# Latent attention of a decoder step: one transfer per cache page, earlier loads of the second pair of batches, and another order of scores, turns and values

### What does this kernel compute?

```python
c_past = cache_ckv[page_table].reshape(bd, past_len, KV_LORA)      # 8 samples x 1024 x 256
kr_past = cache_krope[page_table].reshape(bd, past_len, QK_ROPE)   # 8 samples x 1024 x 32
...
def mla_attend(q_lat, q_rope, segments, w_uv):
    scores = []
    for c, kr, mask in segments:
        s = (jnp.einsum('bqhc,bkc->bhqk', q_lat, c, preferred_element_type=jnp.float32)
             + jnp.einsum('bqhr,bkr->bhqk', q_rope, kr, preferred_element_type=jnp.float32)) * SOFTMAX_SCALE
        if mask is not None:
            s = jnp.where(mask, s, NEG_INF)
        scores.append(s)
    p = jax.nn.softmax(jnp.concatenate(scores, axis=-1), axis=-1)
    o_lat, off = [], 0
    for c, _, _ in segments:
        tk = c.shape[1]
        o_lat.append(jnp.einsum('bhqk,bkc->bqhc', p[..., off:off + tk].astype(c.dtype), c))
        off += tk
    return jnp.einsum('bqhc,chv->bqhv', sum(o_lat), w_uv)
...
            op = mla_prompt_attention(ql_p, qr_p, pos_p, c_p, kr_p, w_uv)
            ql_d, qr_d = mla_queries(rmsnorm(hd, ln_mix[l]), pos_d, *qw)
            od = mla_attend(ql_d, qr_d, [(c_past, kr_past, None), (c_d, kr_d, mask_new)], w_uv)
```

### What does the change do?

SyncE loads a page as one transfer of all 128 rows by 640 words (320 KB) in place of two, so that the zero rows under the rotary keys are moved too. Batches 2 and 3 are loaded ahead of the tiles of `w_uq`, in place of ahead of `w_o`. In the prompt's rounds TensorE makes the scores of round d + 2 first, then turns round d, then multiplies by the values of round d - 1; for that `PT` has four buffers, and ScalarE waits for values of two rounds back. VectorE's program is as it was.

```diff
--- before.py
+++ after.py
@@ -240,7 +240,7 @@
         pages = at("pages", M4 + 4288, [1, DB * NPAGES], I32)
         assert M4 + 4480 <= RAW
         PP = [at(f"PP{b}", HL + 512 * b, [P, 512]) for b in range(4)]
-        PT = [at(f"PT{b}", HL + 2048 + 512 * b, [P, 512]) for b in range(2)]
+        PT = [at(f"PT{b}", HL + 2048 + 512 * b, [P, 512]) for b in range(4)]
         COS = at("COS", KON + 2304, [P, TOK])
         SIN = at("SIN", KON + 2592, [P, TOK])
         QROT = at("QROT", KON + 2880, [P, TOK])
@@ -329,14 +329,13 @@
                         sp.wait_ge(pv_done, DUOS + (b - 4) // 2 + 1)
                     for j, number in enumerate(numbers):
                         page = a["pool"][bass.ds(number, 1)].rearrange("a p f -> (a p) f")
-                        sp.dma_start(pg[x][:, j, 0:2 * LAT], page[:, 0:2 * LAT]).then_inc(page_in[x], 16)
-                        sp.dma_start(pg[x][0:ROPE, j, 2 * LAT:], page[0:ROPE, 2 * LAT:]).then_inc(page_in[x], 16)
+                        sp.dma_start(pg[x][:, j, :], page).then_inc(page_in[x], 16)
 
                 if phase == "w_dq":
                     sp.wait_ge(table_in, 16)
                     load_pages(0)
                     load_pages(1)
-                if phase == "w_o":
+                if phase == "w_uq":
                     load_pages(2)
                     load_pages(3)
                 for s in range(SLOTS):
@@ -659,17 +658,19 @@
                         for par in range(2):
                             h, k = heads[par][i], i * (qb + 1) + kb
                             mm = pe.matmul(ps[6 + d % 2][VH * par:VH * par + VH, i * P:(i + 1) * P],
-                                           VV[:, kb, h * VH:(h + 1) * VH], PT[par][:, k * P:(k + 1) * P],
+                                           VV[:, kb, h * VH:(h + 1) * VH], PT[2 * (d % 2) + par][:, k * P:(k + 1) * P],
                                            start=kb == 0, stop=kb == qb)
                 mm.then_inc(pv_done, 1)
 
             d_scores(0)
             d_scores(1)
             for d in range(DUOS):
-                d_turn(d)
                 if d + 2 < DUOS:
                     d_scores(d + 2)
-                d_values(d)
+                d_turn(d)
+                if d >= 1:
+                    d_values(d - 1)
+            d_values(DUOS - 1)
 
 
             pe.wait_ge(qs_ready, 1)
@@ -677,7 +678,7 @@
             def s_scores(j):
                 bk = 3 * (j % 2)
                 for par in range(2):
-                    pe.wait_ge(page_in[(2 * j + par) % 4], 16 * 2 * NPAGES * (j // 2 + 1))
+                    pe.wait_ge(page_in[(2 * j + par) % 4], 16 * NPAGES * (j // 2 + 1))
                 if j >= 2:
                     pe.wait_ge(p_exp, 2 * DUOS + j - 1)
                 elif j == 0:
@@ -1017,9 +1018,9 @@
             def d_turn(d):
                 for par in range(2):
                     act.wait_ge(pt_done, 2 * d + par + 1)
-                    if d >= 1:
-                        act.wait_ge(pv_done, d)
-                    act.activation(PT[par][:], ps[4 + par][:], ACT.Copy).then_inc(pt_ready, 1)
+                    if d >= 2:
+                        act.wait_ge(pv_done, d - 1)
+                    act.activation(PT[2 * (d % 2) + par][:], ps[4 + par][:], ACT.Copy).then_inc(pt_ready, 1)
 
             d_exp(0)
             d_exp(1)
```

### What does the profiler show before the change?

One profiled execution on the slowest core, in us unless ns is written; L12 is line 12 of the kernel. 1 busy time (PEld: TensorE's weight loads), 2 busy tenths in 40 slices (PEclk: granted clock), 3 DMA queues, 4 the chain that ended last, 5 costly groups with the idle time before them and its releaser, 6 DMA issues.

```text
span 2183.8 us, 40887 instructions
## 1 busy us (share of the span) xinstructions
PE 2033.7 (93%) x12978; PEld 1805.2 (83%) x12978; DVE 1402.5 (64%) x3221; ACT 973.9 (45%) x1971; POOL 895.4 (41%) x736
## 2 busy tenths in 40 slices
PE   7989999999999999998964398999999999999997
PEld 5769999999998888886751167999999998888886
DVE  5432995777768878873141102599577776887886
ACT  2535556444445555551130114555644445555554
POOL 0036998666652212200000006698866663221220
PEclk9999999999999999998977588999999999999999
DMA  4333555444469978866322214455544448987883
GB/s 158 104 135 126 189 185 180 144 138 144 135 229 312 315 260 299 289 228 220 107 70 82 82 61 143 136 186 184 171 141 143 135 144 279 314 309 255 301 287 122
DMA packets 120486, 406.36 MB, mean 186 GB/s; under 512 B 15682, under 2 KB 18914, under 8 KB 119394
## 3 DMA queue, kind: packets, MB, share of 16 engines
q1 hardware_dynamic: 97824, 330.61, 43.9%
q0 software_dynamic: 18432, 67.12, 10.6%
q10 hardware_dynamic: 4162, 7.82, 1.0%
HBM read 403.70 MB, written 1.66 MB: 186 GB/s over the span
## 4 chain that ended last, share of the span: by engine, by line
PE 62%; issue 22%; POOL 13%; DMA 1%; DVE 1%; ACTq 0%; POOLq 0%; ACT 0%; DVEq 0%
PE ps L520 32%; POOL lo L1534 13%; PE ps L429 7%; PE ps L430 7%; PE ps L428 7%; PE ps L496 5%; PE ps L608 1%; PE ps L399 1%; PE ps L568 1%; DMA wg<-in_wg 0%; PE ps L374 0%; PE ps L594 0%; POOLq L1533 0%; PE ps L586 0%; DVE RT L1090 0%
## 5 line engine op out<-in xcount | busy, mean ns | idle before, releaser
L800 ACT ACTIVATE hi<-raw 128x512 fp32r<-128x512 f32 x1088 | 653.8, 624 | 491.4 <-PE ps L430 491.3
L1534 POOL TENSOR_TENSOR lo<-raw,hi 128x512 fp32r<-128x512 f32 x576 | 742.8, 1293 | 235.5 <-ACT hi L800 192.3
L428 PE MATMUL ps<-XH,hi 128*128 128x256 f32 (+1 forms) x2304 | 663.7, 288 | 21.6 <-POOL lo L1534 19.7
L429 PE MATMUL ps<-XL,hi 128*128 128x256 f32 (+1 forms) x2304 | 658.7, 286 | 0.0
L430 PE MATMUL ps<-XH,lo 128*128 128x256 f32 (+1 forms) x2304 | 654.9, 284 | 0.0
L428 PEld LDWEIGHTS ps<-XH,hi 128*128 128x128 f32 x2304 | 440.4, 191 | 24.7 <-POOL lo L1534 11.4
L429 PEld LDWEIGHTS ps<-XL,hi 128*128 128x128 f32 x2304 | 439.0, 191 | 0.0
L430 PEld LDWEIGHTS ps<-XH,lo 128*128 128x128 f32 x2304 | 434.8, 189 | 0.0
L520 PE MATMUL ps<-hi,WH 128*128 128x512 f32 x1024 | 398.3, 389 | 0.0
L520 PE MATMUL ps<-hi,WL 128*128 128x512 f32 x1024 | 398.3, 389 | 0.0
L520 PE MATMUL ps<-lo,WH 128*128 128x512 f32 x1024 | 398.3, 389 | 0.0
(11 more groups left out here) (251 smaller groups left out, 2033.0 us busy)
## 6 DMA issues: line engine op xcount, KB each, us to landing
raw<-in_stream SPq DMA_DIRECT2D x592, 512.0 KB, 3.5
pg<-in_pool SPq DMA_DIRECT2D x64, 256.0 KB, 2.9
SK<-in_sk ACTq DMA_DIRECT2D x2, 1024.0 KB, 6.5
X<-in_x SPq DMA_DIRECT2D x1, 1152.0 KB, 5.4
out_y<-X SPq DMA_DIRECT2D x1, 1152.0 KB, 4.2
wg<-in_wg ACTq DMA_DIRECT2D x1, 1024.0 KB, 10.2
rows<-in_u_rows,SE POOLq DMA_INDIRECT x64, 5.5
rows<-in_v_rows,SE POOLq DMA_INDIRECT x64, 6.4
```

Source lines behind the costliest of these rows:

```text
L428: pe.matmul(ps[s][:, 0:n], h, XH[:, c, 0:n], start=c == 0, stop=False)
L429: pe.matmul(ps[s][:, 0:n], h, XL[:, c, 0:n], start=False, stop=False)
L800: act.activation(hi[k % 4][:], raw[s][:, half * HALF:(half + 1) * HALF], ACT.Copy)\
L1534: pool.tensor_tensor(lo[k % 4][:], raw[k // 2][:, half], hi[k % 4][:].bitcast(F32), ALU.subtract)\
```

### How long did it take before?

| what | before |
|---|---|
| time, median of 3 runs | 2183.59 us (2179.98 to 2185.76) |
| profiled execution: its own time, its span | 2185.58 us, 2183.8 us |
| busy share of the span: TensorE, VectorE, ScalarE, GpSimd | 93%, 64%, 45%, 41% |
| mean granted TensorE clock | 0.962 |
| page transfers (first kind: 256.0 KB each, second kind: 16.0 KB) | 64 of each, all from SyncE |

### What happened to the run time?

Run time went down by 1.2%.

| | before | after |
|---|---|---|
| time, median | 2183.72 us (4 runs, 2179.98 to 2185.76) | 2157.14 us (4 runs, 2151.47 to 2158.67) |
| ratio, 95% interval | | 0.9875 (0.9853 to 0.9898) |
| profiled execution: span, mean granted clock | 2183.8 us, 0.962 | 2156.0 us, 0.967 |

The change makes the kernel 26.6 us faster, 1.2%. The two profiled executions differ by 27.8 us, and marks of TensorE's timeline split them: the first matmul on the shared keys (`XNK`), the first prompt scores, the first scores on pages, and the first tile of `w_o`.

The account below looks back on a forecast made before the run. Both changed places were taken as bound by waits, not TensorE's work: 13 us from the rounds, 9 from two refills and 1 from `w_dq` tiles make 23 us off 2183.6. Predicted 2160 us, between 2150 and 2168.

Parts of the forecast that it names:

- The rounds: Prompt's rounds: scores first run while VectorE normalises; 5.8 us a round for about 8.2, 13 us in all with the drain.
- values a round late no longer wait for ScalarE's copies: Prompt's rounds: delaying values by a round removes their wait for ScalarE's copies; no size of its own, within the 13 us.
- The refills: Page buffer refills stopping TensorE about 24 us: half the issues save about 4.5 us each, 9 us for two.
- the rate of 287 GB/s: Page transfers in a refill: 258 GB/s at a share of 0.90 suggests some 287; 2.62 MB take 9.1 us a batch.
- The tiles of `w_dq`: Weight tiles of `w_dq`: they come sooner, for a gain of 1 us.
- batches 2 and 3 gain nothing themselves: Earlier load of page batches 2 and 3: they land long before use, so no gain of their own.
- The strongest way to no gain: Pages at only about 240 GB/s, refills still 24 us, rounds still 8 us: time stays 2184 us; chance of same 0.04.

### Why was the prediction right, and where its terms were off?

The main cause is the place of the scores in TensorE's program. VectorE normalises round d + 1 only behind the maximum of round d + 2 (its program order: normalise d, maximum of d + 2, normalise d + 1). Before, the scores of round d + 2 stood behind the turn of round d, which itself waits for VectorE; each round ran turn, scores, maximum, normalise in sequence. With scores ahead of the turn alone, and nothing else changed, the stretch of the prompt's rounds (from the first scores to the first scores on pages) went from 51.73 to 37.46 us; with the whole order it is 36.43 us, and 35.91 us with the whole change. The second cause is the number of issues for the pages: one transfer per page alone cut each stop of TensorE for a refill of the page buffers from about 24 to 19.0 us. On one chip the order alone took 16.3 us off (2185.57 to 2169.28 us) and one transfer per page alone 10.8 us (to 2174.75 us); their sum, 27.1 us, accounts for the 26.6 us of the whole change, though the second of the two is a median of runs that spread over 15 us.

The forecast was a gain of 23 us, to 2160 us; measured are 26.6 us, and 2157.14 us. By term:

- The rounds, forecast to gain about 13 us, gained 15.8 us. The mechanism held, the size was low. The prediction took TensorE's busy time at the clock of before, 5.8 us a round, as the floor. But with shorter gaps the granted clock rose: over the whole stretch the mean went from 0.76 to 0.85, and TensorE's busy time for the same 273 matmuls listed from 35.29 to 29.16 us, beside an idle time that fell from 16.4 to 6.8 us. On TensorE's timeline some 6 of the 15.8 us are thus its own work, done faster, and the rest are waits. Rounds reached 4.4 us, and there VectorE was the limit, with 17.16 of 18 us busy, not TensorE. That the clock came with the order and not with the pages is shown by the changes one at a time: order alone 30.20 us busy at 0.83, one transfer alone 34.01 us at 0.79. After the change the clock was 1.00 (the level of 2.4 GHz) in the middle of the rounds, where TensorE was busy 15.27 of 18 us, and 0.62, most of it at the level of 1.2 GHz, in the last 9 us, behind waits of 1.3 and 2.2 us; before, it was 0.79 over 33 us in which TensorE was busy 23.03 us. The page TensorE: Matmul & The Clock Gate of the Trainium skill (Part 1: The HAM clock gate) says that "the default state is throttled, and activity releases the throttle"; these traces agree.
- That values a round late no longer wait for ScalarE's copies was forecast as a part of the gain: this step missed as a cause of its own. Values a round late alone left the stretch at 51.70 us, since the scores already covered the copies: before, TensorE waited for them in the last two rounds alone, 2.0 us. Only once scores stood ahead did it have waits to remove in the four rounds ahead of those, of 0.74 to 0.98 us each, and about 1 us in all (37.46 to 36.43 us, one trace of each).
- The refills, forecast to fall by 4.5 us each and 9 us for two, fell by 4.8 and 4.4 us, 9.2 us. They went as forecast: the second batch's first issue came 8.9 us into the stop (forecast: 9), and TensorE went on 10.5 us later (forecast: 9.1 us of transfers and 1.5 us more, which stood there without a row). Before, issues set the pace, and a page landed 2.9 us after its issue; after, eight issues take some 4 us and their 2.62 MB about 8.5 us (309 GB/s), so a page landed 5.0 us after its issue. But the rate of 287 GB/s was in part luck. It was 258 GB/s divided by a DMA share of 0.90, as if the rate at a full share followed from that; in the first refill after the change the share was 0.90 at 277 GB/s and 1.04 at 410 GB/s, in two neighbouring stretches of 2 us. With page numbers read ahead, so that sixteen issues follow each other, the pages moved at 357 GB/s in the mean of 14 us, with 9 us of them at 400 GB/s, and the refills fell to 16.9 and 16.6 us. The page DMA: Bandwidth & Descriptors of the Trainium skill (Specifications) gives a limit of about 358 GB/s from HBM per core, which is a stack's 716 GB/s over two cores; the mean of 14 us agrees, but the 9 us at 400 GB/s, with one core at work, lie above it, and the measurement decides. With twice the issues for the same bytes the first rose to 28.5 us. So in the changed kernel the reading of numbers holds back part of the refill, and the transfers the rest; the issues would bind again if there were twice as many. A page's two issues took 1.03 us before the change, and its 272 KB at 357 GB/s would take 0.78 us, an estimate from these runs. The same page of the Trainium skill (Issuing engines are not separate DMA queues) calls the time to initiate a DMA "usually small relative to the DMA itself"; in the kernel before it was not, and the measurement decides.
- The tiles of `w_dq`, forecast to come 1 us sooner, brought 4.5 us: this term was much too small. The cause is pages that are issued in 4 rather than 8 us a batch: the stretch from the first matmul on the shared keys to the prompt's scores fell from 97.18 to 92.74 us with one transfer per page alone, and did not fall with the order alone (98.99 us). TensorE no longer waits 1.95 us for the first tile, and the matmuls on `w_dq` take 15.68 us in place of 18.49. In all five kernels with two transfers per page TensorE waits 1.7 to 6.5 us there, and these matmuls take 18.0 to 18.7 us; in all three with one transfer it does not wait, and they take 15.68 us. Their first row, and a window of 8 us, before and then after:

```profile
1017.18 18.49 PE L399 MATMUL ps<-XM,raw 128*128 128x288 f32 x64 [1.95 <-issue]
...
1018.00:1026.00 8.00, 8.00 (x25) 5.89 (x24) 1.28 (x4) 0.41 (x1) 0.00 (x0) 0.71 0.32 118
```

```profile
1017.74 15.68 PE L398 MATMUL ps<-XM,raw 128*128 128x288 f32 x64
...
1018.00:1026.00 8.00, 8.00 (x35) 6.27 (x34) 3.44 (x5) 1.15 (x3) 0.00 (x0) 1.00 0.67 209
```

  TensorE is busy throughout both windows, and does 25 matmuls at a granted clock of 0.71 in the one and 35 at 1.00 in the other.
- That batches 2 and 3 gain nothing themselves by being loaded earlier held. With one transfer per page and the old place the stretch ahead of the prompt's scores is 92.74 us, with the new place 92.72 us.
- The strongest way to no gain, pages no faster and turns held up behind scores, did not happen: the turn finds its probabilities ready, and waits at most 0.23 us in the middle rounds.

What stays open: scores alone first and values alone late were measured in one run each, so their stretches in the trace carry the argument, not their times. The code ahead of the changed part took 2.7 us longer in the profiled execution after than in that before, against the change; one pair of traces does not tell why. One transfer per page alone spread from 2162 to 2177 us over seven runs, at a mean clock of 0.971 in the shortest and 0.963 in one of the longest; the trace is of a run of 2165.66 us, so where the longer ones spend their time is not shown. Why pages moved at some 320 GB/s in the first 4 us of the run with numbers read ahead, and at 400 behind them, is not shown either.

### What carries over to other kernels?

In a pipeline of engines that each work in program order, put on the engine that feeds the others the work for a later round ahead of the work that waits on them; look for an engine that is told to do a later round's step before the current round's, since that ties both to the feeder's order. Count the issues of small transfers as work of the issuing engine: where a wait for data is as long as issues plus register reads, fewer issues shorten it even if more bytes move, until the transfers themselves bind. When gaps between matmuls close, the granted clock can rise, as it did here, and TensorE's own work gets shorter too; look up which engine is the next limit.

### What did the runs show of the hardware beyond the forecast?

- An issue from SyncE for half the rows cost more, not less: 0.65 us from one to the next for 64 rows of 2,560 bytes, against 0.52 us for those of 128 rows of 2,560 or of 2,048 bytes and of 32 rows of 512 bytes.
- Reading eight page numbers between two batches takes SyncE some 4.4 us, with 4.9 to 5.1 us from the last issue of one batch to the first of the next; that is as long as eight issues.
- Page loads of 2,560-byte rows reached 357 GB/s in the mean of 14 us, and 400 GB/s over 9 us of these, when sixteen of them were issued without a break. Before, with two issues a page and the reading of numbers between the batches, the windows of the refills show 179 GB/s.
- After a stop of some 20 us TensorE restarts at the lower of its two clock levels, 1.2 GHz (granted 0.50 in a window inside a stop): the first eight matmuls on pages took 3.29 to 3.68 us after a refill, eight of the same kind without a stop ahead 1.94 us.
